# A hybrid decoder block on eight cores: the first norm's gain moved to kv's weights, kv by halves of row blocks, and halo tiles of 128 output columns

## The chip, the cores and the metric

The kernel runs on all 8 cores of one Trainium2 chip. Each core computes 128 of the 1024 tokens and nothing is exchanged between cores. The time is the device time of the slowest core, in microseconds (us); the time of a kernel is the median of its runs. TensorE (PE) does the matrix products, and its weight loads are listed apart as PEld. VectorE is DVE, ScalarE is ACT, GpSimd is POOL, and SyncE (SP) issues nearly all transfers.

## What is computed

```
h = rms_norm(x, g_mix)
cb, cc, cx, q, k, v, gate_c, gate_a = split(h @ w_in)
conv_out = (cb * causal_depthwise_conv(cc * cx, conv_w)) @ w_conv_out      # 3 taps
q, k = partial_rotary(q), partial_rotary(k)
attn = softmax with sinks over a window of 128 tokens (own block and the one before)
merged = sigmoid(gate_c) * conv_out + sigmoid(gate_a) * (attn @ w_attn_out)
x = x + merged @ w_o
h = rms_norm(x, g_ffn)
x = x + (silu(h @ w_gate) * (h @ w_up)) @ w_down
return rms_norm(x, g_final)
```

The model width is 1024, with 16 query heads of 64 channels in 4 groups, and an inner width of 2816. All values are float32. `rms_norm(x, g)` is x times g, divided by the root of the mean square of the token. Since the divisor belongs to a token, the kernel applies it behind the products. The gain g belongs to a feature, a row of the weights, so it has to be on one of the two factors ahead of a product.

## The kernel before

**Weights.** All weights come as a stream of 36 chunks in the order of use (kv, cc0, cx0, q0, q1, cc1, cx1, cb0, ...). A chunk is 1024 rows by 512 columns, 2 MB, held as 8 row blocks of 128 rows side by side. The first chunk, kv, is loaded in eight parts, the others in two halves. Raw weights have 6 slots, and SP issues a chunk when the one 6 places before is done (`chunk_done`).

**Precision.** A product is made of three fast passes. ACT copies a factor to a rounded high part (`split_high`, w_hi, 3 slots), and DVE subtracts that from the raw value to get the low part (`split_low`, w_lo), which it writes over the raw weights. PE multiplies high by high, high by low and low by high, 128x128 by 128x512 each: 24 products a chunk.

**The start.** Tokens come turned, features on partitions, as h_f (own) and hp_f (the 128 tokens before, the neighbour). DVE multiplies both by g_mix (`gain_first`, L986), ACT and DVE split the results to a_hi and a_lo (own) and b_hi and b_lo (neighbour). Meanwhile PE runs 34 products of zeros (`WARM_UP`, L447). Then it does kv: first all 8 row blocks for the own tokens, then all 8 for the neighbour (`k8` with two targets, L470). ACT squares h_f and hp_f, POOL adds the squares up from 1024 columns to 128 (L338), and PE sums over partitions (L475). From that come the divisors rstd, without which kv's results can't leave PSUM.

**The halo.** The convolution of cc * cx reaches back two tokens, so two tokens of the neighbour need cc and cx as well. `halo` holds these in 32 columns. As weights of 32 columns they fill a quarter of the array's columns, so four tiles j stand side by side (`halo_half`, L461), directly on the raw weights, in plain float32, of which the trace shows two passes for each product:

```
k, col = 4 * half + 2 * (j // 2) + step, j % 2 * 2 * P
last = nc.tensor.matmul(halo_out[...][rows, 0:2 * P], halo[:, k, :],
                        w_raw[i % RAW_SLOTS][:, k * N + col:k * N + col + 2 * P], ...)
```

Tiles 0 and 1 hold 256 output columns each, over half of the rows, and tiles 2 and 3 the same columns over the other rows. What stands in PSUM are thus partial sums. ACT copies them out, times the neighbour's divisor (`leave_halo`, four times: cc0, cx0, cc1, cx1), to halo_c. PE then turns them to features on partitions and adds the partial sums, with a selection matrix `halo_pick` of 4 columns (`turn_halo`, L562, four products for a cc and cx pair). DVE multiplies cc by cx (`gate_halo`, L1032 and L1034) into the first two columns of u_t, which the taps of the convolution read (`add_taps`, L1077).

The halo products read raw weights. So DVE may not write the low half of cc0, cx0, cc1 or cx1 before the halo products of that half are done (`split_low` waits for `halo_done`).

**Order.** There is no planner. Each engine runs the instructions in the order in which its block of code issues them, and semaphores join them. On PE, `between` puts an operation in the middle of a chunk: cx0's first halo half in cc0, turn_halo(0) in q0, both halves of cc1's halo in q1, the scores of group 0 and cx1's first halo half in cc1. On ACT, the copy of scores (`softmax_start`, L799) and the exponentials (L806) stand between splits of coming chunks. DVE takes the scores up at L1042, and `gate_u` (L1024) makes cc * cx for the own tokens.

## Time and profile before

| what | value |
|---|---|
| median of 3 runs | 252.64 us (252.32 to 253.69) |
| profiled execution | 253.01 us |
| its span, slowest core (4) | 250.5 us |
| spans of the cores | 249.1 to 250.5 us |
| PE busy | 241.2 us (96%) |
| DVE busy | 209.4 us (84%) |
| ACT busy | 183.1 us (73%) |
| DMA | 77.59 MB, mean 310 GB/s |

The span runs from the first instruction of a core to its last; the time of the execution also has what lies around it. A record is one instruction in the trace. Matmuls are pipelined, so a record's duration is longer than the distance from one to the next, and PE's busy share says little by itself. An idle time is put down to the semaphore that came last. ACT's and DVE's idle time costs nothing unless somebody waits for them.

### The profile page before, as it was taken

To read this page: it belongs to the slowest core of one execution; us is meant where nothing else is said; L and a number is where in the kernel's file an instruction comes from. 1 tells how busy PE (TensorE), PEld (TensorE's weight loads), DVE (VectorE), ACT (ScalarE), POOL (GpSimd) and SP (SyncE) were. 2 spreads that over 40 slices of the span, in tenths; PEclk is the share of its full clock that TensorE was granted. 3 is DMA by queue.
4 is the path that set the end of the run, shared out by engine and by line. 5 is a ranking of instruction groups with operands and counts; after the bars stand their busy time and mean duration, and the time that the engine had idled before them with its cause. 6 is when DMAs were issued, how large, how long until landed. Compare 5 with 4: busy or idle time off the path is not lost.

```text
span 250.5 us, 3223 instructions; the slowest of 8 cores (249.1 to 250.5 us)
## 1 busy us (share of the span) xinstructions
PE 241.2 (96%) x1206; PEld 190.4 (76%) x1206; DVE 209.4 (84%) x194; ACT 183.1 (73%) x200; POOL 11.6 (5%) x28
## 2 busy tenths in 40 slices
PE   7999999999999999999999999999999999999990
PEld 6886778775777777788888877888888888887870
DVE  4592679665999999999999969999999879479772
ACT  4738399778998879859856766997776676386912
POOL 0403120220000000000000000000000000000000
PEclk9999999999999999999999999999999999999996
DMA  6999999999999999999999999999999999999102
GB/s 147 312 339 332 335 330 347 340 328 344 335 292 324 326 356 336 348 328 348 347 338 348 343 348 344 323 340 321 339 332 347 335 338 349 339 345 312 73 0 84
DMA packets 12974, 77.59 MB, mean 310 GB/s; under 512 B 1440, under 2 KB 1696, under 8 KB 4256
## 3 DMA queue, kind: packets, MB, share of 16 engines
q1 hardware_dynamic: 12672, 77.07, 92.0%
q10 hardware_dynamic: 288, 0.34, 0.4%
q8 instruction: 9, 0.15, 0.2%
q14 instruction: 5, 0.04, 0.0%
HBM read 76.87 MB, written 0.52 MB: 309 GB/s over the span
## 4 chain that ended last, share of the span: by engine, by line
PE 78%; DVE 16%; issue 2%; ACT 1%; DVEq 0%
PE proj_ps L380 37%; PE sum_ps L400 11%; PE wide_ps L380 10%; DVE w_lo L956 9%; PE sum_ps L380 4%; PE sum_ps L447 4%; PE wide_ps L400 4%; PE turn_ps L438 3%; PE sum_ps L461 1%; DVE row_max L1044 1%; DVE scores L1042 1%; PE sum_ps L543 1%; PE turn_ps L461 1%; DVE h_f L1077 1%; ACT w_hi L704 1%
## 5 line engine op out<-in xcount | busy, mean ns | idle before, releaser
L956 DVE TENSOR_TENSOR w_lo<-w_raw,w_hi 128x2048 fp32r<-128x2048 f32 (+2 forms) x82 | 162.4, 2017 | 22.2 <-ACT w_hi L704 10.8
L704 ACT ACTIVATE w_hi<-w_raw 128x2048 fp32r<-128x2048 f32 (+1 forms) x80 | 134.4, 1722 | 17.8 <-DMA w_raw<-in_w_stream 13.5
L380 PE MATMUL proj_ps<-w_hi,a_hi 128*128 128x512 f32 x160 | 44.9, 402 | 0.0
L380 PE MATMUL proj_ps<-w_hi,a_lo 128*128 128x512 f32 x160 | 43.1, 391 | 0.0
L380 PE MATMUL proj_ps<-w_lo,a_hi 128*128 128x512 f32 x160 | 43.0, 391 | 0.0
L380 PEld LDWEIGHTS proj_ps<-w_hi,a_lo 128*128 128x128 f32 x160 | 30.0, 188 | 6.7 <-DVE a_lo L968 0.2
L380 PEld LDWEIGHTS proj_ps<-w_lo,a_hi 128*128 128x128 f32 x160 | 29.9, 188 | 6.7 <-DVE w_lo L956 0.4
L380 PEld LDWEIGHTS proj_ps<-w_hi,a_hi 128*128 128x128 f32 x160 | 28.6, 188 | 7.4 <-issue 1.9
L400 PE MATMUL sum_ps<-w_hi,b_hi 128*128 128x512 f32 x44 | 17.2, 391 | 0.0
L400 PE MATMUL sum_ps<-w_hi,b_lo 128*128 128x512 f32 x44 | 17.1, 389 | 0.0
L400 PE MATMUL sum_ps<-w_lo,b_hi 128*128 128x512 f32 x44 | 12.3, 389 | 0.0
L447 PE MATMUL sum_ps<-b_hi 128*128 128x512 f32 x34 | 10.8, 490 | 1.5 <-DVE b_hi L981 1.5
L447 PEld LDWEIGHTS sum_ps<-b_hi 128*128 128x128 f32 x34 | 8.4, 250 | 3.4 <-DVE b_hi L981 1.5
L380 PE MATMUL wide_ps<-w_hi,a_hi 128*128 128x512 f32 x40 | 11.0, 397 | 0.0
L380 PE MATMUL wide_ps<-w_hi,a_lo 128*128 128x512 f32 x40 | 10.7, 390 | 0.0
L380 PE MATMUL wide_ps<-w_lo,a_hi 128*128 128x512 f32 x40 | 10.7, 390 | 0.0
L691 ACT ACTIVATE b_hi<-turn_ps 128x512 fp32r<-128x512 f32 (+1 forms) x8 | 4.5, 566 | 7.2 <-PE turn_ps L438 7.2
L400 PEld LDWEIGHTS sum_ps<-w_lo,b_hi 128*128 128x128 f32 x44 | 8.3, 188 | 1.7
L400 PEld LDWEIGHTS sum_ps<-w_hi,b_lo 128*128 128x128 f32 x44 | 8.3, 188 | 1.7
L400 PEld LDWEIGHTS sum_ps<-w_hi,b_hi 128*128 128x128 f32 x44 | 8.3, 188 | 1.7
L806 ACT ACTIVATE scores<-scores,neg_max 128x128 f32<-128x128 f32 x16 | 6.2, 391 | 3.8 <-DVE sink_arg L1050 3.7
L968 DVE TENSOR_TENSOR b_lo<-turn_ps,b_hi 128x512 fp32r<-128x512 f32 (+1 forms) x8 | 5.2, 652 | 4.3 <-ACT b_hi L691 4.3
(159 smaller groups left out, 261.9 us busy)
## 6 DMA issues: line engine op xcount, KB each, us to landing
w_raw<-in_w_stream SPq DMA_DIRECT2D x68, 1024.0 KB, 18.9
w_raw<-in_w_stream SPq DMA_DIRECT2D x12, 256.0 KB, 7.9
h_f<-in_xt_own SPq DMA_DIRECT2D x2, 256.0 KB, 4.2
hp_f<-in_xt_prev SPq DMA_DIRECT2D x2, 256.0 KB, 8.2
x<-in_x_own SPq DMA_DIRECT2D x1, 512.0 KB, 27.2
u_t<-in_g_final SPq DMA_DIRECT2D x1, 512.0 KB, 14.7
out_tokens<-x SPq DMA_DIRECT2D x1, 256.0 KB, 2.6
out_tokens<-x ACTq DMA_DIRECT2D x1, 256.0 KB, 3.5
```

Source lines behind the costliest of these rows:

```text
L380: last = nc.tensor.matmul(out, st[:, k, :], weights[meets_low][:, cols(k)], start=(k == 0 and j == 0), stop=(k == KT - 1 and j == len(pass ...
L400: return nc.tensor.matmul(ps[:, cols(n)], st[:, base + k, :], w[:, at:at + N], start=first, stop=final)
L438: last = nc.tensor.transpose(bank[:, j, :], src, ident)
L447: last = nc.tensor.matmul(sum_ps[:, 0:N], b_hi[:, 0, :], b_hi[:, 0:4, :], start=True, stop=True)
L461: last = nc.tensor.matmul(halo_out[HALO_OF.index(name)][rows, 0:2 * P], halo[:, k, :], w_raw[i % RAW_SLOTS][:, k * N + col:k * N + col + 2 ...
L543: last = nc.tensor.matmul(sum_ps[odd * HEAD:(odd + 1) * HEAD, 2 * g * P:2 * (g + 1) * P], v[:, own, kv_head * HEAD:(kv_head + 1) * HEAD], ...
L691: return nc.scalar.activation(dst, src, ACT.Copy, scale=scale).then_inc(done, 1)
L704: nc.scalar.activation(w_hi[i % HI_SLOTS][:, part], w_raw[i % RAW_SLOTS][:, part], ACT.Copy).then_inc(w_hi_ready, step)
L806: nc.scalar.activation(scores[g % 2][:, t, :], scores[g % 2][:, t, :], ACT.Exp, bias=neg_max[:, at], scale=SCALE, accum_out=exp_sum[:, at] ...
L956: V.tensor_tensor(lo, raw, hi.bitcast(F32), ALU.subtract).then_inc(w_lo_ready, end - first)
L968: V.tensor_tensor(dst, whole, hi.bitcast(F32), ALU.subtract).then_inc(split_lo, 1)
L1042: V.copy_predicated(s[:], take_cur[:], by_group(wide_ps[:])[:, :, 1, :]).then_inc(scores_merged, 1)
```

## The change

**Gain.** For kv, g_mix no longer goes onto the tokens but onto kv's weight rows, in the split itself: ACT's copy gets the gain as its scale (`scale_kv`), and DVE forms raw times gain minus high in one instruction (`low_kv`). Own tokens are split without gain to new tiles x_hi and x_lo (in the memory of q and tanh_c, used later), neighbour tokens without gain to b_hi and b_lo. The other chunks still need tokens with gain: h_g, now in u's memory, is made behind kv's splits, with its own a_hi and a_lo. For the neighbour only the two halo tokens are multiplied by the gain, by DVE, straight into `halo`.

**kv.** A function of its own, `keys_and_values`, takes row blocks 0 to 3 of the own tokens, 0 to 3 of the neighbour, 4 to 7 of the own and 4 to 7 of the neighbour, with the same 48 products. hp_f's first half is loaded ahead of weight block 4 instead of block 7. The warm-up has 26 products instead of 34.

**Squares.** Both squares on ACT now stand behind h's splits, and the additions of the squares are on DVE instead of POOL.

**Halo.** Each tile j holds 128 output columns over all rows, so a half of a chunk is 16 products of 128 columns instead of 8 of 256. No partial sums remain, so the product cc * cx can be formed before turning: ACT copies cc's 128 columns (`leave_halo`, twice instead of four times), DVE multiplies by cx from PSUM (`gate_halo`), PE turns with one product and a `halo_pick` of 8 columns (`turn_halo`), and DVE copies the result (`leave_halo_u`).

```diff
-WARM_UP = 34
+WARM_UP = 26
...
-            load_weights(0, range(1, 7))
+            load_weights(0, range(1, 4))
             load_turned(hp_f, xt_prev_d, 0, xt_prev_loaded)
-            load_weights(0, (7,))
+            load_weights(0, range(4, 8))
             load_turned(hp_f, xt_prev_d, 1, xt_prev_loaded)
...
-                for step in range(2):
+                for k in range(4 * half, 4 * half + 4):
                     for j in range(4):
-                        rows = slice(HALO_COLS * j, HALO_COLS * (j + 1))
-                        k, col = 4 * half + 2 * (j // 2) + step, j % 2 * 2 * P
-                        last = nc.tensor.matmul(halo_out[HALO_OF.index(name)][rows, 0:2 * P], halo[:, k, :],
-                                                w_raw[i % RAW_SLOTS][:, k * N + col:k * N + col + 2 * P],
-                                                start=(half == 0 and step == 0), stop=(half == 1 and step == 1))
+                        last = nc.tensor.matmul(halo_out[HALO_OF.index(name)][HALO_COLS * j:HALO_COLS * (j + 1), 0:P],
+                                                halo[:, k, :], w_raw[i % RAW_SLOTS][:, k * N + j * P:k * N + (j + 1) * P],
+                                                start=(k == 0), stop=(k == KT - 1))
...
-            k8("kv", [(kv_ps[1], OWN, ()), (kv_ps[0], PREV, ())], ready=("h0", "prev0"), steps=KT)
+            def keys_and_values():
+                hi, lo = w_hi[0], w_lo[0]
+                for half in range(2):
+                    for own, t_hi, t_lo, name in ((1, x_hi, x_lo, "x"), (0, b_hi, b_lo, "prev")):
+                        pe.wait_ge(split_hi, SPLIT[f"{name}{half}"])
+                        for k in range(4 * half, 4 * half + 4):
+                            pe.wait_ge(w_hi_ready, k + 1)
+                            nc.tensor.matmul(kv_ps[own], t_hi[:, k, :], hi[:, cols(k)], start=(k == 0), stop=False)
+                            if k % 4 == 0:
+                                pe.wait_ge(split_lo, SPLIT[f"{name}{half}"])
+                            nc.tensor.matmul(kv_ps[own], t_lo[:, k, :], hi[:, cols(k)], start=False, stop=False)
+                            pe.wait_ge(w_lo_ready, k + 1)
+                            last = nc.tensor.matmul(kv_ps[own], t_hi[:, k, :], lo[:, cols(k)], start=False,
+                                                    stop=(k == KT - 1))
+                last.then_inc(chunk_done, 1)
...
-                pe.wait_ge(halo_read, 2 * half + 2)
+                pe.wait_ge(halo_gated, half + 1)
...
-                for w in range(2):
-                    for j in range(2):
-                        last = nc.tensor.matmul(halo_ps[:, w * 4 + 2 * j:w * 4 + 2 * j + 2, :],
-                                                halo_c[:, w, j * P:(j + 1) * P], halo_pick, start=True, stop=True)
-                last.then_inc(halo_turned, 1)
+                nc.tensor.matmul(halo_ps, halo_u_f, halo_pick, start=True, stop=True).then_inc(halo_turned, 1)
...
+                nc.scalar.activation(w_hi[0][:, cols(k)], w_raw[0][:, cols(k)], ACT.Copy, scale=gain[:, k:k + 1]
+                                     ).then_inc(w_hi_ready, 1)
...
+                V.scalar_tensor_tensor(w_lo[0][:, cols(k)], w_raw[0][:, cols(k)], gain[:, k:k + 1],
+                                       w_hi[0][:, cols(k)].bitcast(F32), ALU.mult, ALU.subtract).then_inc(w_lo_ready, 1)
```

On DVE, before: from its first wait to kv's last split; now: from kv's last four low blocks to cc0's low halves. w_lo_49 is the low part in slot 0, w_lo_50 that in slot 1; q is the memory of h_g before, and u is that of hp_g before and of h_g after. Before:

```order
L986 TENSOR_TENSOR q<-h_f,first_table 128x512
L968 TENSOR_TENSOR a_lo<-q,a_hi 128x512
L956 TENSOR_TENSOR w_lo_49<-w_raw,w_hi 128x512
L986 TENSOR_TENSOR q<-h_f,first_table 128x512
L956 TENSOR_TENSOR w_lo_49<-w_raw,w_hi 128x512 x2
L968 TENSOR_TENSOR a_lo<-q,a_hi 128x512
L956 TENSOR_TENSOR w_lo_49<-w_raw,w_hi 128x512 x4
L986 TENSOR_TENSOR u<-hp_f,first_table 128x512
L956 TENSOR_TENSOR w_lo_49<-w_raw,w_hi 128x512
L968 TENSOR_TENSOR b_lo<-u,b_hi 128x512
L986 TENSOR_TENSOR u<-hp_f,first_table 128x512
L968 TENSOR_TENSOR b_lo<-u,b_hi 128x512
```

Now:

```order
L1014 SCALAR_TENSOR_TENSOR w_lo_49<-w_raw,first_table,w_hi 128x512 x4
L982 TENSOR_TENSOR b_lo<-hp_f,b_hi 128x512
L1000 TENSOR_TENSOR u<-h_f,first_table 128x512 x2
L1029 TENSOR_TENSOR halo<-hp_f,first_table 128x8x2
L982 TENSOR_TENSOR a_lo<-u,a_hi 128x512 x2
L1039 TENSOR_TENSOR cb<-cb 128x512
L1039 TENSOR_TENSOR cb<-cb 128x256
L1039 TENSOR_TENSOR cb<-cb 128x128
L1039 TENSOR_TENSOR u_t<-u_t 128x512
L1039 TENSOR_TENSOR u_t<-u_t 128x256
L1039 TENSOR_TENSOR u_t<-u_t 128x128
L970 TENSOR_TENSOR w_lo_50<-w_raw,w_hi 128x2048 x2
```

The two gain passes of the neighbour are gone, the own ones (L1000) have moved behind kv's eight low blocks, and the six additions (L1039) are new on this engine.

On PE, from the middle of q0 to the middle of q1: turn_halo(0) is L562 before and L568 now, and the halo products of cc1 are L461 and L452 (here names carry their slot, as w_hi0). Before:

```order
L562 MATMUL sum_ps<-table,tanh_c 128x4 x4
L380 MATMUL proj_ps0<-w_hi0,a_hi 128x512 x4
L380 MATMUL proj_ps0<-w_hi0,a_lo 128x512 x4
L380 MATMUL proj_ps0<-w_lo3_52,a_hi 128x512 x4
L380 MATMUL proj_ps1<-w_hi1,a_hi 128x512 x4
L380 MATMUL proj_ps1<-w_hi1,a_lo 128x512 x4
L380 MATMUL proj_ps1<-w_lo4_53,a_hi 128x512 x4
L461 MATMUL sum_ps<-w_raw5,halo_55 32x256 x16
```

Now:

```order
L568 MATMUL sum_ps<-table,tanh_c 128x8
L373 MATMUL proj_ps0<-w_hi0,a_hi 128x512 x4
L373 MATMUL proj_ps0<-w_hi0,a_lo 128x512 x4
L373 MATMUL proj_ps0<-w_lo3_52,a_hi 128x512 x4
L373 MATMUL proj_ps1<-w_hi1,a_hi 128x512 x4
L373 MATMUL proj_ps1<-w_hi1,a_lo 128x512 x4
L373 MATMUL proj_ps1<-w_lo4_53,a_hi 128x512 x4
L452 MATMUL sum_ps<-w_raw5,halo_56 32x128 x32
```

Four selection products have become one, and 16 halo products of 256 columns have become 32 of 128. All else stands where it stood.

On DVE, from the end of cx0's low halves to cc1's. Before:

```order
L956 TENSOR_TENSOR w_lo_51<-w_raw,w_hi 128x2048
L956 TENSOR_TENSOR w_lo_52<-w_raw,w_hi 128x2048 x2
L956 TENSOR_TENSOR w_lo_53<-w_raw,w_hi 128x2048
L1024 SCALAR_TENSOR_TENSOR u<-proj_ps,rstd,u 128x512
L956 TENSOR_TENSOR w_lo_53<-w_raw,w_hi 128x2048
L1032 COPY halo_cx<-sum_ps 128x8
L1034 TENSOR_TENSOR u_t<-sum_ps,halo_cx 128x2x2x2
L956 TENSOR_TENSOR w_lo_54<-w_raw,w_hi 128x2048 x2
```

Now:

```order
L970 TENSOR_TENSOR w_lo_51<-w_raw,w_hi 128x2048
L970 TENSOR_TENSOR w_lo_52<-w_raw,w_hi 128x2048
L1065 SCALAR_TENSOR_TENSOR tanh_c<-turn_ps,rstd_halo,tanh_c 128x128
L970 TENSOR_TENSOR w_lo_52<-w_raw,w_hi 128x2048
L970 TENSOR_TENSOR w_lo_53<-w_raw,w_hi 128x2048
L1055 SCALAR_TENSOR_TENSOR u<-proj_ps,rstd,u 128x512
L970 TENSOR_TENSOR w_lo_53<-w_raw,w_hi 128x2048
L1071 COPY u_t<-sum_ps 128x4x2
L970 TENSOR_TENSOR w_lo_54<-w_raw,w_hi 128x2048 x2
```

The gate of the halo (L1065) now stands between the two low halves of chunk q0, ahead of the selection, and behind the selection only a copy (L1071) is left.

## Rows read from the trace of the kernel before

**Rows 1.** The page: busy us by engine, then tenths in 40 slices.

```profile
PE 241.2 (96%) x1206; PEld 190.4 (76%) x1206; DVE 209.4 (84%) x194; ACT 183.1 (73%) x200; POOL 11.6 (5%) x28
...
DVE  4592679665999999999999969999999879479772
...
DMA  6999999999999999999999999999999999999102
```

**Rows 2.** Spans and mean granted TensorE clock of the cores.

```profile
core 4: 250.5 us, clock 0.992
core 5: 250.4 us, clock 0.994
```

**Rows 3.** The chain of waits in order of time: start us, us, what.

```profile
1.49 10.76 PE sum_ps L447 x34
12.25 10.94 PE sum_ps L380 x48
23.19 1.86 PE wide_ps L461 x32
...
28.34 1.00 PE turn_ps L461 x16
...
42.46 0.79 PE sum_ps L562 x8
...
95.44 1.08 PE sum_ps L543 x8
```

**Rows 4.** DVE in order of time: start, us, operation [idle before <-releaser].

```profile
59.01 2.29 DVE L956 TENSOR_TENSOR w_lo<-w_raw,w_hi 128x2048 fp32r<-128x2048 f32 x1 [4.59 <-PE sum_ps L461]
61.22 0.74 DVE L1042 COPY_PREDICATED scores<-take_cur,wide_ps 128x512 f32<-128x512 uint8 x1
...
68.48 0.73 DVE L1042 COPY_PREDICATED scores<-take_cur,wide_ps 128x512 f32<-128x512 uint8 x1
...
83.23 0.16 DVE L1032 COPY halo_cx<-sum_ps 128x8 f32<-128x8 f32 x1
83.43 0.17 DVE L1034 TENSOR_TENSOR u_t<-sum_ps,halo_cx 128x8 f32<-128x8 f32 x1
```

**Rows 5.** ACT in order of time, 58 to 67 us, same columns.

```profile
58.45 0.67 ACT L799 ACTIVATE scores<-wide_ps,table 128x512 f32<-128x512 f32 x1
59.86 1.92 ACT L704 ACTIVATE w_hi<-w_raw 128x2048 fp32r<-128x2048 f32 x1 [0.74 <-DMA w_raw<-in_w_stream]
...
65.88 0.67 ACT L799 ACTIVATE scores<-wide_ps,table 128x512 f32<-128x512 f32 x1
```

**Rows 6.** DMA issues near 32.3, 195.4, 195.8; ACT's waits, 181 to 215 us.

```profile
w_raw<-in_w_stream SPq DMA_DIRECT2D x1, 1024.0 KB, 24.2
...
w_raw<-in_w_stream SPq DMA_DIRECT2D x1, 1024.0 KB, 19.9
...
w_raw<-in_w_stream SPq DMA_DIRECT2D x2, 1024.0 KB, 21.6
...
ACT w_hi L704 <- DMA w_raw<-in_w_stream: 9.5, 10, 1.4
```

**Rows 7.** Warm-up products alone: stretch, us, busy (records), clock, DMA, GB/s.

```profile
2.00:7.00 5.00, 5.00 (x13) 3.90 (x12) 1.00 0.96 208
8.00:12.00 4.00, 4.00 (x19) 3.19 (x17) 1.00 1.00 330
```

**Rows 8.** ACT, then DVE, in order of time in kv's stretch.

```profile
14.10 0.63 ACT L704 ACTIVATE w_hi<-w_raw 128x512 fp32r<-128x512 f32 x1 [0.94 <-DMA w_raw<-in_w_stream]
...
10.01 2.52 DVE L956 TENSOR_TENSOR w_lo<-w_raw,w_hi 128x512 fp32r<-128x512 f32 x2 [2.17 <-ACT w_hi L704]
```

**Rows 9.** Halo products by engine and operation: ns min/median/max, first and last start.

```profile
L461 PEld LDWEIGHTS wide_ps<-w_raw,halo x32: 106/110/111, 23.1 to 24.5; 128*32 128x32 f32 x32
L461 PE MATMUL wide_ps<-w_raw,halo x32: 379/379/403, 23.1 to 24.7; 128*32 128x256 f32 x32
```

**Rows 10.** ACT in order of time near 219 us.

```profile
219.21 5.53 ACT L704 ACTIVATE w_hi<-w_raw 128x2048 fp32r<-128x2048 f32 x3
```

More of the change, by code:

```diff
@@ L485, in squares_and_halo @@
                 halo_half("cx0", 0)
-            own_k8("cc0", between=squares_and_halo)
+            own_k8("cc0", ready=("h0",), between=squares_and_halo)
             halo_half("cx0", 1)
@@ L724, in square_first @@
                                      ).then_inc(first_squared, 1)
+            split_x(0)
+            act.wait_ge(first_table_loaded, 16)
+            scale_kv(0)
+            split_x(1)
+            for row in range(1, 4):
+                scale_kv(row)
+            split_prev(0)
+            for row in range(4, 8):
+                scale_kv(row)
+            split_prev(1)
             split_h(0)
-            split_high(0, 0, 1)
             split_h(1)
             square_first(0, h_f)
-            split_high(0, 1)
-            split_prev(0)
-            split_prev(1)
-            act.wait_ge(setup_done, 3)
-            copy(halo[:, :, 0:HALO_TOKENS], hp_g[:, :, P - HALO_TOKENS:P], halo_ready)
             square_first(1, hp_f)
@@ L773, in leave_probs, with leave_halo @@
                 copy(pt_all[g % 2][:], turn_ps[(TURN[f"p{g}"] - 1) % 2][:], pt_all_ready)
-            def leave_halo(which):
-                act.wait_ge(halo_done, 2 * which + 2)
-                if which >= 2:
-                    act.wait_ge(halo_turned, 1)
-                copy(halo_c[:, which % 2, :], halo_out[which][:, 0:2 * P], halo_read, rstd_halo[:])
+            def leave_halo(half):
+                act.wait_ge(halo_done, 4 * half + 2)
+                if half:
+                    act.wait_ge(halo_gated, 1)
+                copy(halo_c, halo_out[2 * half][:, 0:P], halo_read, rstd_halo[:])
             act.wait_ge(chunk_done, AT["cc0"] + 1)
@@ L1082, in _ @@
             dve.wait_ge(mask_ready, 1)
+            split_after("kv")
+            gate_halo(0)
+            split_after("cc0")
             gate_u(0)
             split_low(AT["q1"], 4, 8)
-            gate_halo(0)
+            leave_halo_u(0)
             split_low(AT["cc1"], 0, 4)
@@ L1255, in shape_constants @@
     halo_rows[P - HALO_TOKENS + j % HALO_TOKENS, j] = 1.0
-    halo_pick = np.zeros((P, 2 * HALO_TOKENS), f32)
-    for block in range(2):
+    halo_pick = np.zeros((P, 4 * HALO_TOKENS), f32)
+    for block in range(4):
         for t in range(HALO_TOKENS):
-            halo_pick[HALO_COLS * block + t::2 * HALO_COLS, HALO_TOKENS * block + t] = 1.0
+            halo_pick[HALO_COLS * block + t, HALO_TOKENS * block + t] = 1.0
     shared = {"halo_pick": halo_pick, "ident": np.eye(P, dtype=f32), "keep_cur": (j[:, None] <= j[None, :]).astype(f32),
```

112 lines of the change are left out of this document (61 added, 51 removed).

## The prediction

> **What bounds the kernel now.** I read the page first: TensorE (PE) is busy for 96% of the span, VectorE (DVE) is at nine tenths from the tenth slice on, and the DMA engines are at nine tenths from the second slice to nearly the end [rows 1]. Three resources are near full, so the question is which of them each stretch waits for. The slowest cores are 4 and 5, at 250.5 and 250.4 us [rows 2]; I work on core 4.
>
> The chain of waits answers it in order of time [rows 3]. From 1.49 us it is PE alone: 34 warm-up products, 48 products of kv, then chunk after chunk with halo products between. At 59.01 it passes to DVE, which had waited 4.59 us for the first half of cx1's halo products, since the low halves of that slot may not be written over the raw weights before [rows 4]. From there DVE works without a gap until PE takes the chain back at 95.44 [rows 3, 4]. After that it is nearly all PE, with a short passage through ScalarE (ACT) and DVE near 219 [rows 10].
>
> DMA is in no link of the chain, but it stands close behind it. The queue holds a long backlog: half a chunk issued at 32.3 us lands 24.2 us later, one issued at 195.4 lands 19.9 us later [rows 6]. When slots come free earlier, transfers only queue longer. **Landing times are therefore fixed, whatever PE does**, and a change that moves PE forward eats into the distance between a landing and its use. ACT already waits for landings: at 59.86, and ten times between 181 and 215 [rows 5, 6].
>
> **The change, part by part.** Sizes are for core 4.
>
> Warm-up: eight products fewer. The granted clock reads 1.00 throughout, but products ran at about half the pace in 2 to 7 us (13 records in 5 us) of that in 8 to 12 (19 in 4 us) [rows 7], as at 1.2 and at 2.4 GHz; what goes is the fast end. A fast product takes 10.94/48 = 0.228 us [rows 3], so kv may start 8 x 0.228 = **1.82 us earlier**, at 10.4 instead of 12.25.
>
> Can kv be fed then? Own row blocks 0 to 3 need x's first tiles and four weight blocks, which the order of transfers brings first, ahead of any neighbour tile. The new order needs neighbour tiles at 10.4 + 12 x 0.228 = 13.2, blocks 4 to 7 at 15.9, the second neighbour half at 18.6. The last weight block landed at 14.1 before [rows 8], so its high part is there at 14.7 and its low part a DVE step of some 0.7 later; the second neighbour half lands next behind it, an estimated half microsecond later, and needs about 0.7 + 0.7. That is 16.1, or 16.4 behind the last low part, for a use at 18.6: no stall, 2 us of room. Interleaving own and neighbour is what makes this room, and applying g_mix in the split itself (a scale on ACT, a fused multiply and subtract on DVE, same sizes) takes the gain pass out from in front. POOL's additions, beside which two DVE splits took 2.52 us instead of 1.4 [rows 8], are gone as well. The removed work comes back behind kv on DVE: two gain passes, h's low halves, the halo tile and six additions, about 1.4 + 1.4 + 0.2 + 2.8 = 5.8 us from 16.4 to 22.2. DVE must next write cc0's low halves after the first halo half, at 21.4 + 1.0 = 22.4. It just fits. If it did not, each late microsecond past 0.4 would reach PE at cc0. ACT's two squares also move behind kv, at no cost, since ACT waited there for the means.
>
> Halo products: 16 of 128 columns per half instead of 8 of 256. One half takes 1.86 - 1.00 = 0.86 us in a run of two [rows 3]: eight products, two passes each, four column tiles side by side, so four groups of 0.215 us. 256 columns in 0.215 us is 0.107 for 128. Eight such groups are 0.86 again, if the weight loads stay hidden. Before, 32 loads of 110 ns stood beside 32 passes [rows 9]. No row shows eight groups so close together; the bounds are 0.86 below and 8 x (0.107 + 0.110) = 1.74 above, a load fully exposed. I take 0.88, near the lower end, because the loads of four tiles already ran beside products. Seven halves lie ahead of 59.01: **+0.14 us** (0 to +6.2).
>
> Selection: turn_halo had 4 products, 8 passes, 0.79 us [rows 3]; one product has 2 passes. 6 x 0.099 = **-0.59 us** for the first, on the path. It now waits for DVE's gate, but DVE does this one low half earlier than u's gate, ahead of the 42.46 at which PE asks. On DVE this 128x128 product stands ahead of u's gate, whose result PE needs at the start of q1. If that comes late it costs at most the product's own length, an estimated 0.3 us (u's gate on four times the columns is one instruction of DVE's 0.7 kind); I count zero and keep 0.3 for the range. The second selection lies in the stretch where PE waits for DVE anyway: zero.
>
> DVE between 59 and 95.4, where every microsecond counts: halo_cx and its product go (0.28 us from start to end) [rows 4]; a 128x128 gate (0.3) and a copy of 8 columns (0.1) come. **+0.12 us**, bounds 0 and 0.3.
>
> ACT: two of four halo copies go, and none of them stands between a landing and the copies spoken of below: zero.
>
> **The sum, and where it is cut.** At 59.01 the gain is 1.82 + 0.59 - 0.14 = 2.27 us. Then DVE needs two copies from ACT. The first ended at 58.45 + 0.67 = 59.12 and DVE took it up at 61.22: 2.1 us of slack [rows 4, 5]. But ACT is tied to a landing there: the split ahead of it, 1.9 us long, ended where it begins, so it began at 56.6, right behind the landing at 32.3 + 24.2 = 56.5 [rows 6]. The next split began at 59.86 with its landing [rows 5], and behind it follow a table load, the exponentials and three copies, whose last ends at 65.88 + 0.67 = 66.55. DVE takes that up at 68.48 [rows 4]: **1.93 us of slack, and none of it moves**, since only the landing decides. Of 2.27 us, 0.34 become a DVE wait. Behind it DVE pays 0.12 more: **1.81 us** arrive at 95.4.
>
> The rest keeps it. PE had stalls there before and gains 0.6 more from the second selection, so DVE stays the bound to 95.4. Between 181 and 215 splits run at their landings, but ACT may be up to two chunks ahead, 2 x 24 x 0.228 = 11 us, and PE's waits for high parts stand nowhere in the chain there. At 219.21 three splits run in a row [rows 10]. The second starts at 219.21 + 5.53/3 = 221.0. Its half was issued right behind the one of 195.4, at 195.8, and the two take 21.6 us on average, so it takes 23.3 and landed at 219.1 [rows 6]: 1.9 us of slack. 1.81 just passes.
>
> The profiled execution took 253.01 us, 2.5 more than its span; 253.01 - 1.81 = 251.2. It lies 0.37 above the median of 252.64, so against the median: 252.64 - 1.8 = **250.8 us**.
>
> **The rivals.**
>
> A, the landings cut deeper. Landings shift by some tenths from run to run, and the slack on the slowest core may be 1.0 to 1.6, not 1.93. Against it: core 5, equally slow, need not have the same landing. Time: 252.64 - (0.9 to 1.4) = 251.2 to 251.7.
>
> B, halo loads partly exposed. A selection pass, whose 4 columns are nothing beside its 128-column load, takes 0.099 us [rows 3]; a 32-column load is a quarter, 0.025. If that shows once per group, a half costs 0.86 + 0.20 = 1.06, seven halves 1.4 us more: 1.82 + 0.59 - 1.4 - 0.12 = 0.9, so 251.75. For it: twice as many loads per column. Against it: 32 load records of 110 ns, in groups of four at once, disappear beside the passes of 1.86 us before. The Trainium skill, "TensorE: Matmul & The Clock Gate", section "The mechanism", says that a load overlaps a running matmul only when the row group differs; all halo tiles share their row groups and differ by columns, so by it loads would show in this way. By it the time would be this rival's. The rows can't separate the two: a group of 0.215 us is what its columns take or columns and a little load [rows 3, 9].
>
> C, halo loads wholly exposed: **slower**. A half costs 1.74, seven halves 6.2 us more. 1.82 + 0.59 - 6.2 = -3.8, less 0.12: 256.5 us. It decides from the point where a half costs (1.82 + 0.59 - 0.12)/7 = 0.33 us more, 0.04 per group of four. For it stands only that no row shows groups of 0.107 us.
>
> D, the change does not do what it says: kv starts earlier but starves for weights or neighbour tiles, so that kv ends as before. Then 0.59 - 0.14 - 0.12 = 0.3 remains: 252.3. Against it: 2 us of room above.
>
> E, more than forecast: landings on the slow cores come early enough and 2.2 arrive: 250.3.
>
> **How the numbers follow.** Forecast 0.56, A 0.14, B 0.11, C 0.06, D 0.07, E 0.06. A measurement of this kernel tells about 0.5%, 1.26 us, from no change; the line is at 251.38. Faster: forecast, E, half of A: 0.56 + 0.06 + 0.07 = 0.69, and 0.02 of B: 0.71. Same: the rest of A and B, and D: 0.23. Slower: C, 0.06. The range holds the forecast with 0.4 either way, A, B and E; it leaves out C and most of D: 250.1 to 252.1.
>
> **What would show it.** Right: kv's first product at 10.4 and its last start near 21.2 without gaps; 32 passes of 128 columns in about 0.9 us; DVE begins cx1's low halves near 56.7, then a gap of 0.1 to 0.4 us before one of the first two copies into scores; ACT's splits at 56.6 and 59.9 where they were; PE takes over near 93.6. Wrong: a halo half above 1.0 us (B, C); gaps in kv behind 15.9 (D); landings that have themselves moved earlier, which would break the argument that the queue fixes them; a stretch 59 to 95 in which PE, not DVE, is late.

## The result, and the profile after

| | before | after |
|---|---|---|
| median of 20 runs each, same chip | 252.89 us | 251.83 us |
| lowest to highest | 251.93 to 254.8 | 250.81 to 254.04 |
| ratio, 95% interval | | 0.996 [0.9945, 0.9976] |
| profiled execution | 253.01 us, span 250.5 | 252.95 us, span 251.1 |

The gain is 1.06 us (0.4%), real but smaller than the 1.8 us of the forecast. The profiled execution of after is the third slowest of its 20 runs, 1.1 us above their median, so its trace shows more of the loss than a usual run has. In many executions of the later chips the cores 0 to 3 or 4 to 7, which share a die, had a lower granted clock than the other four and took longer, and such runs are read for each four by themselves. The page and the spans of the profiled execution, which answer to [rows 1, 2]:

```profile
PE 239.1 (95%) x1314; PEld 189.6 (75%) x1314; DVE 212.2 (84%) x201; ACT 184.8 (74%) x199; POOL 7.8 (3%) x22
...
DVE  2598497666999999999999969999979859769774
...
DMA  7999999999999999999999999999999999998002
...
PE 53%; DMA 21%; DVE 14%; issue 4%; SPq 4%; ACT 2%; DVEq 0%; ACTq 0%
...
L708 ACT ACTIVATE w_hi<-w_raw 128x2048 fp32r<-128x2048 f32 (+1 forms) x72 | 130.3, 1844 | 29.2 <-DMA w_raw<-in_w_stream 25.5
```

```profile
core 1: 247.8 us, clock 0.995
...
core 4: 251.1 us, clock 0.994
core 5: 248.0 us, clock 0.996
```

The same two kinds of line from the page of before (the chain by engine, ACT's splits with their idle time):

```profile
PE 78%; DVE 16%; issue 2%; ACT 1%; DVEq 0%
...
L704 ACT ACTIVATE w_hi<-w_raw 128x2048 fp32r<-128x2048 f32 (+1 forms) x80 | 134.4, 1722 | 17.8 <-DMA w_raw<-in_w_stream 13.5
```

PE is busy 2.1 us less, as the change promises. But DMA, in no link of the chain before, now holds 21% of it, and ACT waits 25.5 us for landings instead of 13.5. And the cores part: 1 and 5 end 2.2 and 2.4 us earlier than they did, core 4 later. Over the 20 runs of after, the mean of the cores' spans is 248.75 us and the latest core stands at 250.1; each of the eight was the latest at least once, core 5 four times, core 4 five times. The time of a run is that of its latest core.

**Where the gain is made.** PE on core 4 in order of time, kv and the first halo products (two halves, 64 passes):

```profile
9.52 0.39 PE L468 MATMUL sum_ps<-w_hi,x_hi 128*128 128x512 f32 x1
...
11.65 0.50 PE L468 MATMUL sum_ps<-w_hi,x_hi 128*128 128x512 f32 x1
11.99 0.39 PE L471 MATMUL sum_ps<-w_hi,x_lo 128*128 128x512 f32 x1
12.44 0.50 PE L473 MATMUL sum_ps<-w_lo,x_hi 128*128 128x512 f32 x1
12.78 0.40 PE L468 MATMUL sum_ps<-w_hi,b_hi 128*128 128x512 f32 x1
...
20.95 0.39 PE L473 MATMUL sum_ps<-w_lo,b_hi 128*128 128x512 f32 x1
21.27 1.95 PE L452 MATMUL wide_ps<-w_raw,halo 128*32 128x128 f32 x64
```

The halo products of before in the same view:

```profile
23.12 1.93 PE L461 MATMUL wide_ps<-w_raw,halo 128*32 128x256 f32 x32
```

The loads and passes of after:

```profile
L452 PEld LDWEIGHTS wide_ps<-w_raw,halo x64: 106/110/111, 21.3 to 22.8; 128*32 128x32 f32 x64
L452 PE MATMUL wide_ps<-w_raw,halo x64: 272/273/297, 21.3 to 22.9; 128*32 128x128 f32 x64
```

The halo products begin 1.85 us earlier, and two halves take 1.95 us against 1.93 (in the chain of waits 1.88 against 1.86).

**Where core 4 loses it.** The chain of waits of after, core 4, in order of time (start us, us, what):

```profile
11.54 25.14 DMA w_raw<-in_w_stream
...
36.76 0.10 ACT w_hi L708
36.86 1.72 issue
38.58 0.68 ACT u L695
...
39.30 3.01 PE proj_ps L373 x12
42.31 0.12 PE sum_ps L568 x2
42.43 5.83 PE proj_ps L373 x24
48.26 1.88 PE sum_ps L452 x64
...
58.42 0.04 DVEq L968
58.46 0.45 issue
58.91 2.29 DVE w_lo L970
...
95.43 1.08 PE sum_ps L551 x8
```

The chain of before over the same places, beside [rows 3]:

```profile
43.25 5.55 PE proj_ps L380 x24
48.80 1.86 PE sum_ps L461 x32
...
58.93 0.04 DVEq L954
58.97 0.04 issue
59.01 2.29 DVE w_lo L956
```

The second half of q0's weights, issued at 11.54, landed 25.14 us later. ACT's split waited for it, and behind that split stands the copy of cc0 (L695), without which PE may not begin q0. PE stood until 39.30, which leaves 0.15 of the 1.85 us at the selection (42.31 instead of 42.46). The selection takes 0.12 us instead of 0.79. The stretch behind it takes 5.83 instead of 5.55, since PE waits there for u. So the halo half for which DVE waits ends only 0.51 us earlier than before (58.42 instead of 58.93).

Then comes a cost of the change's own that has nothing to do with landings. The wait of DVE for that halo half is over at 58.42, but its low half begins at 58.91, 0.49 us later, where it took 0.08 before. Every core of every trace of a kernel with both parts of the change shows it, 0.47 to 0.50 us, at every clock and also with the loads halved; the kernels with one part alone show 0.08 on every core, like before. It costs 0.40 us just where DVE becomes the bound. What DVE does in that time, no trace shows. With it, DVE begins cx1's low halves only 0.10 us earlier than before, and at 95.43 against 95.44 nothing of the gain is left.

Core 1, whose landing came in time, in DVE's order of time, after and then before:

```profile
57.04 2.29 DVE L970 TENSOR_TENSOR w_lo<-w_raw,w_hi 128x2048 fp32r<-128x2048 f32 x1 [5.00 <-PE sum_ps L452]
```

```profile
59.54 2.29 DVE L956 TENSOR_TENSOR w_lo<-w_raw,w_hi 128x2048 fp32r<-128x2048 f32 x1 [4.59 <-issue]
```

There 2.50 us arrive, out of 2.81 us that its halo products began earlier (20.87 instead of 23.68) and the selection's 0.67. DVE's stretch ends at 93.51 instead of 95.93. The other cores lie between: 2.30, 1.47, 1.04, 1.03, 0.77 and 0.57 us at the same place.

The rest is lost at the end. The chain of after again, from 195 us on, and ACT's split there:

```profile
195.76 27.05 DMA w_raw<-in_w_stream
...
222.89 1.93 ACT w_hi L708
...
227.12 0.75 DVE act_pair L1245
```

```profile
222.89 1.92 ACT L708 ACTIVATE w_hi<-w_raw 128x2048 fp32r<-128x2048 f32 x1 [1.27 <-DMA w_raw<-in_w_stream]
```

The half that the prediction had landing at 219.1 [rows 6, 10] was issued at the same time as before and landed at 222.8. The activation of pair 4, PE's turn and the last chunks follow from it, and the last products end 1.5 us later than before (245.2 against 243.7).

### The profile page after: what moved, and what is told of

It is laid out like the page before. It is cut to its first block, busy times and chain, and to the rows that moved or that the text cites. A ratio compares the mean times of both kernels' runs of the same rounds, so it can differ in the third digit from the quotient of the medians.

```text
span 251.1 us, 3430 instructions; the slowest of 8 cores (247.8 to 251.1 us)
## 1 busy us (share of the span) xinstructions
PE 239.1 (95%) x1314; PEld 189.6 (75%) x1314; DVE 212.2 (84%) x201; ACT 184.8 (74%) x199; POOL 7.8 (3%) x22
## 4 chain that ended last, share of the span: by engine, by line
PE 53%; DMA 21%; DVE 14%; issue 4%; SPq 4%; ACT 2%; DVEq 0%; ACTq 0%
PE proj_ps L373 30%; DMA w_raw<-in_w_stream 21%; PE sum_ps L393 9%; DVE w_lo L970 7%; PE wide_ps L373 5%; PE wide_ps L393 4%; SPq L281 3%; PE turn_ps L431 2%; PE sum_ps L452 1%; DVE row_max L1080 1%; DVE scores L1078 1%; PE sum_ps L551 1%; DVE pt_cur L1104 1%; ACT w_hi L708 1%; DVE h_f L1113 1%
## 5 line engine op out<-in xcount | busy, mean ns | idle before, releaser
L970 DVE TENSOR_TENSOR w_lo<-w_raw,w_hi 128x2048 fp32r<-128x2048 f32 (+2 forms) x74 | 156.6, 2150 | 18.1 <-ACT w_hi L708 10.7
L708 ACT ACTIVATE w_hi<-w_raw 128x2048 fp32r<-128x2048 f32 (+1 forms) x72 | 130.3, 1844 | 29.2 <-DMA w_raw<-in_w_stream 25.5
L440 PE MATMUL sum_ps<-b_hi 128*128 128x512 f32 x26 | 8.2, 485 | 1.5 <-DVE b_hi L995 1.5
L695 ACT ACTIVATE b_hi<-turn_ps 128x512 fp32r<-128x512 f32 (+1 forms) x8 | 4.5, 565 | 6.0 <-PE turn_ps L431 6.0
L373 PEld LDWEIGHTS wide_ps<-w_hi,a_lo 128*128 128x128 f32 x40 | 7.5, 188 | 1.6
L373 PEld LDWEIGHTS wide_ps<-w_lo,a_hi 128*128 128x128 f32 x40 | 7.5, 188 | 1.6
L440 PEld LDWEIGHTS sum_ps<-b_hi 128*128 128x128 f32 x26 | 6.3, 246 | 3.0 <-DVE b_hi L995 1.5
## 6 DMA issues: line engine op xcount, KB each, us to landing
w_raw<-in_w_stream SPq DMA_DIRECT2D x68, 1024.0 KB, 21.5
```

Of the source, the lines that this page charges most:

```text
L373: last = nc.tensor.matmul(out, st[:, k, :], weights[meets_low][:, cols(k)], start=(k == 0 and j == 0), stop=(k == KT - 1 and j == len(pass ...
L440: last = nc.tensor.matmul(sum_ps[:, 0:N], b_hi[:, 0, :], b_hi[:, 0:4, :], start=True, stop=True)
L695: return nc.scalar.activation(dst, src, ACT.Copy, scale=scale).then_inc(done, 1)
L708: nc.scalar.activation(w_hi[i % HI_SLOTS][:, part], w_raw[i % RAW_SLOTS][:, part], ACT.Copy).then_inc(w_hi_ready, step)
L970: V.tensor_tensor(lo, raw, hi.bitcast(F32), ALU.subtract).then_inc(w_lo_ready, end - first)
```

## The experiments

**The theories.** L: the stream of loads is nearly as long as the work; what is saved on PE early is lost again where weights land late, and the slowest core is the one whose weights land latest. W: the changed steps themselves cost time somewhere behind kv. S, within L: it is the rate of the stream that binds, not the order of work around it; its rival: the copies queued behind splits carry the loss.

**Loads halved.** From cb0 on each load brings half its columns, which the split uses twice. DVE subtracts the high part from itself, so the low parts of these chunks are zeros. The loads:

```diff
+                    if i > AT["cx1"]:
+                        width = (part.stop - part.start) // 2
+                        part, here = slice(part.start, part.start + width), here[:, 0:width]
                     sp.dma_start(w_raw[slot][:, part], here).then_inc(part_loaded(i, j)[0], 16)
```

> The kernel before, but from chunk cb0 on only the first half of each weight transfer is made. ACT's high parts read that half twice, and DVE's low parts subtract the high part from itself; every instruction keeps its shape and engine. So half of the weights from the eighth chunk on are left out, and half of the DMA time with them. Landing theory: the kernel before was hardly ever stopped by a landing, so its time falls by at most 0.5 us, to 252.4 to 252.9. Rival (the engines are slowed by DMA traffic itself): it falls by more than 1 us.

> The changed kernel with the same lightening as the one beside it; the same half of the weights is left out. Landing theory (the gain made at kv is lost where ACT's queue stands behind a transfer that hasn't landed, above all at cb0 and from 180 us on): against the kernel beside it the gain is now 1.8 to 2.4 us instead of 1.06, and the spans of the eight cores lie within 1.5 us of each other instead of 3.3. What stays lost is what chunk q0's second half costs, whose transfer is not lightened. Rival (work moved to DVE and ACT, or dearer halo products, eat the gain): it stays at 1.1 us or less.

Measured: 256.13 us (255.51 to 256.39) and 253.69 (253.28 to 254.09), 2.44 us apart, where the rival had 1.1 or less. With the loads out of the way the change keeps about what it removes in kv and at the selection (1.85 + 0.67). Two expectations failed. e1 was 18 us faster than before on its chip, not 0.5, since its clock was 0.977 where before had 0.88; that says nothing of either theory. That traffic slows the engines' own instructions, its rival, does not fit ACT's splits: 1844 ns each in after and 1843 beside the heavy copies below. And the spans of e2's cores lay 1.6 to 2.8 us apart in its six runs, not within 1.5, no closer than the 2.2 us of after on average; with clocks of 0.970 to 0.978 the cores differ without any landing. The median time from issue to landing in e2's page:

```profile
w_raw<-in_w_stream SPq DMA_DIRECT2D x56, 512.0 KB, 7.5
```

The chip granted less clock than the first: before took 274.30 us there at a mean of 0.88. That makes the next two runs ones at a low clock, where PE is slower and the loads as fast.

**The parts alone.** e3 has the new kv, the gain on its weights, the squares added on DVE and 26 warm-up products, with the old halo; e4 has the new halo with the old kv and 34.

> The part on kv alone: gain on kv's weights, kv by halves, 26 warm-up products, squares added on DVE, with the halo products, selection and gates of the kernel before. Landing theory: kv ends 1.8 us earlier as in the changed kernel, turn_halo costs 0.79 us again in q0, and since landings cut anyway, 0.5 to 1.1 us of gain remain against before. Rival (the halo part costs something): it beats the changed kernel, with a gain of 1.5 or more.

> The halo part alone on the kernel before: tiles of 128 output columns, one selection product, gate before it. Landing theory: 0.55 us less on PE in q0, far below the slack to the landings, less 0.12 us on DVE between 59 and 95: a gain of 0.3 to 0.6 us, with a halo half at 0.86 to 0.9 us. Rival (halo loads exposed): slower than before by 0.5 us or more, halo halves above 1 us.

Measured against before: e3 0.9924 [0.9899, 0.9949], e4 0.9965 [0.9945, 0.9986], that is 2.1 and 1.0 us of some 274. Both are above what the landing theory had, 0.5 to 1.1 and 0.3 to 0.6: it was made for a clock near 1.0. e3 reached the 1.5 of its rival, but that rival had the halo part cost something, and e4 gains. The sum is 3 us at a clock of 0.88, about three times what both together gave at 0.995.

**All of them on one chip, with a reordered version.** e8 puts work that is no split ahead of splits that wait for a landing. ScalarE's lines first, then VectorE's, where the second low half of gu5 moves behind the activation of pair 4:

```diff
-            split_high(AT["kv"] + AHEAD)
+            split_high(AT["kv"] + AHEAD, 0, 4)
...
             leave_halo(0)
+            split_high(AT["kv"] + AHEAD, 4)
...
-            split_high(AT["q1"] + AHEAD, 0, 4)
             softmax_start(0)
-            split_high(AT["q1"] + AHEAD, 4)
+            split_high(AT["q1"] + AHEAD, 0, 4)
...
             leave_halo(1)
+            split_high(AT["q1"] + AHEAD, 4)
...
-                        split_low(AT[f"gu{PAIRS - 1}"], 4, 8)
...
+                if p == PAIRS - 2:
+                    split_low(AT[f"gu{PAIRS - 1}"], 4, 8)
```

> The changed kernel itself, nothing left out, beside its two parts and a reordered version on one chip. Theory L (landings: the 1.85 us that kv gives back is kept only where a core's weights land early enough, and the slowest of eight cores is the one whose weights land latest): at a granted clock near 1.0 about 0.995 of before, as measured once (0.996); at a clock near 0.88, where TensorE is slower than the loads, the sum of the two parts of the earlier pair of runs, 0.992 x 0.9965 = 0.989. Rival W (the change itself costs time somewhere after kv, whatever the loads do): 0.996 at either clock.

> Before with the new kv and the shorter warm-up, the halo as it was. Theory L: at a granted clock near 1.0 the whole of the change's gain or a little less, 0.995 to 0.998 of before; at a clock near 0.88 0.992 as it was. Rival W: the gain of kv is 1.8 us at any clock, 0.993, and the halo takes 0.8 us of it back in the kernel that has both.

> Before with the new halo, kv and the warm-up as they were. Theory L: at a granted clock near 1.0 within 0.3% of before, since the first halo half no longer waits but what follows stands behind the same landings; at a clock near 0.88 0.9965 as it was. Rival W: 1.003, 0.8 us slower than before.

> The changed kernel with three things put ahead of splits that wait for a landing: on ScalarE the copy of cc0 and of the first halo half ahead of the second half of the split of q0's weights; there the copy of the scores 0 and 1 and of the halo's second gate ahead of the halves of the split of cb0's weights; on VectorE the activation of pair 4 between the two low halves of the last gate-and-up weights. Nothing is left out. Theory L says that the work which is not itself a split should not wait for weights: at a clock near 1.0 it gives back 0.5 to 1.5 us against the changed kernel (0.3 to 0.5 at q0, up to 0.3 in VectorE's stretch, up to 1.2 at the last pair on the cores whose weights land late), so 0.990 to 0.994 of before; at 0.88 nothing beyond 0.2 us. Rival S (the stream itself is late: whatever waits, the last weights land when they land and TensorE ends behind them): no gain over the changed kernel, within 0.3 us.

Measured: before 270.01 us; e5 267.22, e6 267.83, e7 269.44, e8 267.83: ratios of the medians 0.990, 0.992, 0.998 and 0.992. On this chip the cores 0 to 3 had a clock of 0.93 and the cores 4 to 7 one of 0.90 in every kernel, and the latter set the time. The changed kernel gained 2.79 us by the medians. By the mean span of four cores it gained 2.46 us [2.0, 3.0] at 0.90 and 1.48 [1.2, 1.8] at 0.93 (this and the intervals below resample the runs). W had 1.1 at any clock, so as the whole account W falls; it is right in the 0.40 us of DVE above. That the gain is smaller where PE is faster, in the same runs on one chip, is what L says. The parts multiply to 0.990, as measured for both. The halo part alone (e7), however, gained 0.45 us [-0.1, 1.0] at 0.90 and lost 0.45 [0.2, 0.7] at 0.93, at a clock lower by 0.004; whether it costs something near full clock stays open. e8 gave nothing at this clock, as S and its rival both had it.

> The reordered version of e8 again, nothing left out. At a clock near 0.88 to 0.94 as it was, 0.992 of before. At a clock near 1.0, where the changed kernel had 0.996: with S 0.995 to 0.997, with the rival of e11 0.990 to 0.994.

e12, on a chip that granted before 0.95: 259.98 us, 0.9976 [0.9952, 1.0] of before. That is no more than the changed kernel's 0.996 on the first chip, where the rival had 0.990 to 0.994 for a clock near 1.0. The changed kernel itself was not run on this chip, so this does not compare the two orders directly.

**Loads made longer.** Per chunk from cb0 on, 256 KB more are copied to a scratch array that nothing reads.

```diff
+                    if i > AT["cx1"] and j == 0:
+                        sp.dma_start(extra[i], here[:, 0:EXTRA]).then_inc(extra_loaded, 16)
```

> Before with 256 KB more read and written per chunk of weights after cx1, an eighth of the chunk, copied to a scratch array that nothing reads; the output is unchanged. It makes the loads late on purpose, at whatever clock the chip grants. Slower than before by 2 to 12%, ScalarE waiting for landings in most splits from cb0 on. It is the reference of the next run.

> The changed kernel with the same extra copies. Theory L (the gain of kv and halo is used up where the stream of weights is the bound): the difference from e9 shrinks to 0 to 0.8 us, against 2.44 us with the loads halved and 2.8 us at the low clock. Rival W (the change costs time in its own steps at full clock): the difference is 2.4 to 2.8 us, as at the low clock.

> The reordered version of e8 (copies of cc0, first halo half, scores 0 and 1 ahead of landing-bound splits; activation of pair 4 between the low halves) with the same extra copies as e10. Theory S (the stream itself is late, TensorE ends behind the last weights): within 0.5 us of e10. Rival: the work queued behind splits carries the loss, then 0.5 to 1.5 us faster than e10.

Measured: e9 324.93 us, e10 324.64, e11 326.52; before 260.51 on that chip. The extra copies cost far more than I expected (25%, not 2 to 12), so this is the case of a kernel wholly bound by its loads. There the change is worth 0.29 us [-0.7, 1.4], and the means over the cores differ by 0.06 [-0.3, 0.4]: L. From e10's page, the chain by engine, ACT's splits, and issue to landing:

```profile
DMA 53%; PE 31%; SPq 5%; issue 5%; ACT 4%; DVE 1%; ACTq 0%; DVEq 0%
...
L715 ACT ACTIVATE w_hi<-w_raw 128x2048 fp32r<-128x2048 f32 (+1 forms) x72 | 131.9, 1843 | 111.2 <-DMA w_raw<-in_w_stream 111.1
...
w_raw<-in_w_stream SPq DMA_DIRECT2D x68, 1024.0 KB, 32.6
```

e11 was 1.9 us slower than e10, by the means over the cores 1.7 to 2.2: the rival of S falls where loads bind. But S had it within 0.5 us, so S missed its number too, and what the reordering costs there stays open.

**Between the ends, and bytes taken away.** e15 and e16 copy only 32 of the 128 rows, a quarter of the extra bytes. e14 loads g_final behind the last weights:

```diff
-                if i == AT["wo0"]:
-
-                    sp.wait_ge(tap_step, 2 * (TAPS - 1))
-                    sp.dma_start(g_final, g_final_d).then_inc(final_loaded, 16)
+            sp.wait_ge(tap_step, 2 * (TAPS - 1))
+            sp.dma_start(g_final, g_final_d).then_inc(final_loaded, 16)
```

> The changed kernel itself, as the reference for the next three on this chip. Theory L, by the granted clock of this chip: 0.996 of before near 1.0, about 0.994 near 0.95, 0.989 to 0.990 near 0.90.

> The changed kernel with the 512 KB of g_final loaded behind the last weights instead of ahead of g0's; nothing left out. Theory L: the weights behind that place land 512 KB earlier, at the stream's 340 GB/s 1.5 us. Where the stream is the bound (clock near 1.0) it gives 0.8 to 1.5 us against e13, near 0.95 0.2 to 0.8, near 0.90 nothing (within 0.3). Rival (the order of work is the bound, not the stream): within 0.3 us at any clock.

> Before with 32 rows of 2 KB copied to a scratch array per chunk of weights after cx1, a quarter of the extra copies of e9. These cost e9 some 64 us, so a quarter of that, 16 us of stream: the last weights land near 253 us instead of 237, and the time is 264 to 270 us if the stream is the bound.

> The changed kernel with the same. Theory L: within 0.8 us of e15 (its stream starts when it did and is as long), whatever e13 gains against before. Rival W: as much faster than e15 as e13 is than before, or 2.4 us.

Measured: before 277.13 us, e13 272.85, e14 272.22, e15 276.19, e16 274.27. This chip granted the cores 0 to 3 0.87, and they set the time, and the cores 4 to 7 0.91 (one run each of e13 and e16, in which these fell to 0.855 as well, is left out of the means). By the medians the change gained 4.28 us [3.0, 4.8] plain, more than all its terms add up to and not explained, and 1.92 [0.6, 3.5] beside the mild copies. By the mean span of four cores:

| | gain plain | gain beside the mild copies | what the copies cost before |
|---|---|---|---|
| cores 0 to 3, clock 0.87 | 2.94 [2.6, 3.3] | 1.57 [1.1, 2.1] | 0.1 [-0.3, 0.5] |
| cores 4 to 7, clock 0.91 | 2.09 [1.4, 2.8] | -0.29 [-0.9, 0.4] | 2.55 [2.0, 3.2] |

Where the longer stream costs the kernel before something, it takes the whole gain. Where it costs nothing, half of the gain stays, and even that half less is not the stream's alone, since these cores had a clock of 0.862 in e16 and 0.869 in e15. e16 missed its number, 0.8, and e15, expected at 264 to 270, stood at 276.19, because the cores at 0.87, which set the time, are not bound by this stream. Chain and issue to landing in e13's page, then ACT's splits and the same in e16's:

```profile
PE 88%; DVE 6%; issue 4%; ACT 0%; DVEq 0%
...
w_raw<-in_w_stream SPq DMA_DIRECT2D x68, 1024.0 KB, 11.1
```

```profile
L715 ACT ACTIVATE w_hi<-w_raw 128x2048 fp32r<-128x2048 f32 (+1 forms) x72 | 129.4, 1841 | 24.4 <-DMA w_raw<-in_w_stream 15.2
...
w_raw<-in_w_stream SPq DMA_DIRECT2D x68, 1024.0 KB, 20.5
```

e14 gave 0.63 us [0.1, 1.5], a little more than the 0.3 allowed for a kernel that its loads do not bind, and no more on the faster cores (0.34 [-0.4, 1.1]) than on the slower (0.48 [0.2, 0.8]): it decides nothing. The test of S where loads bind whatever the clock:

> e10 once more, as the reference of the next run on the same chip. Theory L: 323 to 327 us whatever clock this chip grants, since the stream of loads sets it.

> e17 with the 512 KB of g_final loaded behind the last weights. Theory L: the weights behind its old place land 512 KB earlier, 1.5 us at the stream's 340 GB/s and up to 1.9 us at the 270 GB/s that e10 shows: 1.0 to 2.0 us faster than e17. Rival (the order of work or the waits for free slots are the bound): within 0.5 us of e17.

Measured: e17 325.39 us, e18 323.94, 1.45 us faster as S had it. The medians of six runs leave -0.04 to 3.3; the mean over all cores, 321.60 against 320.35, leaves 0.6 to 1.9. And e17 stood within 0.8 us of e10, though before took 269.51 us on this chip and 260.51 on that one: in a kernel bound by its loads TensorE's clock hardly counts.

**Side by side**, for the changed kernel of each pair the time from issue to landing (the middle of the cores' medians) and what the change was worth by the mean span of those cores. For the result the spans of before are on record for one execution only, so its gain is that of the slowest core:

| | clock | issue to landing | gain, us |
|---|---|---|---|
| loads halved (e1, e2) | 0.975 | 8 | 1.93 [1.8, 2.1] |
| e13, cores 0 to 3 | 0.87 | 12 | 2.94 [2.6, 3.3] |
| e5, cores 4 to 7 | 0.90 | 12 | 2.46 [2.0, 3.0] |
| e13, cores 4 to 7 | 0.91 | 14 | 2.09 [1.4, 2.8] |
| e5, cores 0 to 3 | 0.93 | 16 | 1.48 [1.2, 1.8] |
| mild copies, cores 0 to 3 | 0.87 | 21 | 1.57 [1.1, 2.1] |
| the result | 0.995 | 21 | 1.06 |
| mild copies, cores 4 to 7 | 0.91 | 24 | -0.29 [-0.9, 0.4] |
| heavy copies (e9, e10) | 0.895 | 33 | 0.06 [-0.3, 0.4] |

A lower clock makes the removed work itself longer (an estimate for the 1.85 + 0.67 us of kv and the selection at 0.87: 2.9), so the rows at 0.87 and 0.90 stand above the first. The cleanest step is that of the cores 4 to 7 on e13's chip, from 2.09 to -0.29: same cores, same clock, a longer stream.

## Why the prediction missed

The stretch from 14 to 215 us of core 4: us, busy of PE, PEld, DVE, ACT and POOL (records), granted clock, DMA share, GB/s. Before, after and e13:

```profile
14.00:215.00 201.00, 200.11 (x1038) 157.30 (x1037) 178.41 (x162) 156.08 (x165) 8.12 (x20) 1.00 1.00 337
```

```profile
14.00:215.00 201.00, 197.57 (x1142) 156.87 (x1141) 179.34 (x167) 155.39 (x164) 7.53 (x17) 1.00 1.00 339
```

```profile
14.00:215.00 201.00, 199.37 (x1095) 160.23 (x1094) 172.16 (x163) 150.28 (x162) 5.77 (x17) 0.91 1.00 339
```

The stream moves 337 to 339 GB/s in these three, at a clock of 1.00 and of 0.91, with the DMA engines at 1.00 throughout. 77.6 MB at that rate are 229 to 230 us. The last weights of core 4 landed at 234.2 before and 237.0 after, and PE ended 9.5 and 8.2 us behind them. On core 4 of e13, at 0.91, PE ended 21.8 us behind the last landing (256.7 and 234.9). At a clock of 0.995 the work thus follows its stream closely to the end, and at 0.91 it does not.

Point by point:

- **Warm-up, -1.82 us.** Measured -1.85 at the end of kv (23.19 to 21.34), but by other terms, and that they cancel is luck. kv began at 9.52, 2.57 us earlier than the 12.09 of before in the same view: 1.82 for the eight products, and 0.75 because the warm-up products ran at the fast pace from about 6 us on (6 a us instead of 4), where they did from about 8 before. And kv was not free of waits: the starts from 11.37 to 13.38 stand 0.26 to 0.45 apart instead of 0.23, 0.6 us in all. The 2 us of room were not there for the first weight blocks.
- **Halo, +0.14, with 0.88 a half.** Right: two halves took 0.02 us longer, and from the first halo product to that of the fourth half it is 9.12 us (21.27 to 30.39) against 9.11 (23.12 to 32.23). Rivals B and C are out: 64 loads of 110 ns, 7 us of them, stand beside 1.95 us of passes. The rule of the Trainium skill, "TensorE: Matmul & The Clock Gate", section "The mechanism", by which loads of tiles that share their row groups would show, is not borne out by the rows of these loads and passes.
- **Selection, -0.59.** Right, and 0.08 too small: 0.12 us instead of 0.79.
- **u's gate, counted at zero with 0.3 for the range.** The upper bound holds, the zero doesn't: all eight cores show 0.3 us of TensorE's weight loads waiting for u (L1055), and core 4 lost 0.28 us there (5.83 us instead of 5.55).
- **DVE's start behind the halo half, in no term.** The 0.40 us described above, on every core. DVE's stretch from there to 95.4 was costed by its instructions alone.
- **2.27 us at 59.01.** Wrong on core 4 (0.10). That cores 1 and 2 show 2.50 and 2.30 is luck: kv alone gave them 2.81 and 3.40 us, and the waits and DVE's 0.40 took the rest. A place was left out: I followed landings to the copies of the scores and to the high parts, but not to the copy of cc0, which stands behind a split that waits for a landing of its own. Six of eight cores show a wait of 0.4 to 1.4 us of PE there.
- **The copies of the scores cut 0.34.** ACT's order of time in after shows the same coupling:

```profile
58.45 1.92 ACT L708 ACTIVATE w_hi<-w_raw 128x2048 fp32r<-128x2048 f32 x1 [1.52 <-DMA w_raw<-in_w_stream]
60.27 0.67 ACT L815 ACTIVATE scores<-wide_ps,table 128x512 f32<-128x512 f32 x1
61.61 1.91 ACT L708 ACTIVATE w_hi<-w_raw 128x2048 fp32r<-128x2048 f32 x1 [0.67 <-DMA w_raw<-in_w_stream]
...
67.53 0.68 ACT L815 ACTIVATE scores<-wide_ps,table 128x512 f32<-128x512 f32 x1
```

  The split that began at 56.6 before begins at 58.45, because its half landed 1.8 us later. The copy at 67.53 ends at 68.21, 0.16 ahead of DVE's use at 68.37, where I had counted 1.93 of slack from one trace. Of the signs named, DVE's start at 56.7, the splits at 56.6 and 59.9 and PE's return at 93.6 all failed on this core (58.91, 58.45 and 61.61, 95.43).
- **"1.81 just passes" at 219.1.** This is the step that failed most. The landing came at 222.8. The two halves issued at 195.4 and 195.8 before took 21.6 us on average [rows 6]; in after, where PE and the issues stood at the same times there,

```profile
w_raw<-in_w_stream SPq DMA_DIRECT2D x2, 1024.0 KB, 25.0
```

  and over the whole kernel the median went from 18.9 to 21.5 us. I took "fixed" to mean fixed from one run to the next, and set 0.4 us for the scatter; the two landings that the sum goes by were 1.8 and 3.7 us later in this run. The last landings of the eight cores lay between 233.7 and 235.2 before and between 232.8 and 237.0 after. On average they did not come earlier (234.4 and 235.0), as the argument of the queue has it, but core by core they are not fixed: on cores 1 and 5, the two that end over 2 us earlier, they came 1.5 and 1.2 us earlier, which was named as a sign of being wrong, and on core 4 2.8 us later. Eight cores draw from this scatter each time.

So it was rival A in kind, "the landings cut deeper", which gave 0.9 to 1.4 us of gain, and 1.06 is what came. I had given it 0.14, since I read the slack as a number of one core. That the number fits A is partly luck, since A has neither the 0.75 us that kv gained more nor the 0.28 and 0.40 lost at u's gate and on DVE. The term that was mis-sized is the slack to the landings: 1.9 us, where in the trace of after the half needed at 221.0 landed at 222.8, 1.8 us too late.

What the runs leave open: at a clock near 1.0 only before and after were run. That the stream takes the gain is shown by the halved loads, by the heavy pair and by the cores at 0.91 beside the mild copies; at a clock near 1.0 only the two traces speak for it, not a run at that clock with one load less; e14, the version that should help there, beat both kernels at 0.87 by the medians and was not run at 1.0.

## What to carry to other kernels

Before you cost a saving on an engine, ask for the DMA share and rate of the whole stretch: where the share is 1.00 for 200 us, the stream has a length of its own, and a saving ahead of it is worth at most the distance between that length and the work's, on the latest core, not on the one in the trace. The median time from issue to landing is the quickest sign: if it grows by what a change saves, the change has been handed to the queue. Follow every landing to all that stands behind its split in the same engine's queue, copies included. And compare the end of a wait with the start of what waited, before and after: an engine can begin later though everything it needs is there.

## What the hardware showed that I had not expected

- Extra copies came with a lower granted clock. On one chip before ran at a mean of 0.953 and the one with extra copies at 0.897, though its PE was busy for 84% of the span. On another, before ran at 0.88 and the kernel with its loads halved at 0.977, but there the low parts were zeros as well, and no run tells which of the two raised the clock.
- DVE began an instruction 0.49 us behind the end of its wait instead of 0.08, on all eight cores in all twelve traces of kernels with both parts of the change and in none of the other eight. The cause is open.
- Four of the chips granted the same kernel 0.995, 0.95, 0.92 and 0.88: 252.9, 260.5, 270.0 and 274.3 us.
- Copying from DRAM to DRAM is dear: 29 copies of 256 KB, an eighth of each chunk, in rows of 2 KB, made the kernel 64 us longer, 2.2 us each (the lower clock included), where 256 KB of the weights at 339 GB/s take 0.77.
